# First expert block's rows: fetched by an indexed transfer instead of built by one-hot products

### What does this kernel compute?

```python
def _moe(h, w_router, b_router, w1, w3, w2):
    scores = jax.nn.sigmoid(jnp.einsum('bld,de->ble', h, w_router))
    ...                                     # best group of experts, then its top two
    _, top_e = lax.top_k(masked, TOP_K)
    top_w = jnp.take_along_axis(scores, top_e, axis=-1)
    top_w = top_w / jnp.sum(top_w, -1, keepdims=True)
    gates = jnp.sum(jax.nn.one_hot(top_e, N_EXPERTS) * top_w[..., None], axis=-2)
    a = jnp.einsum('bld,edf->blef', h, w1)
    g = jnp.einsum('bld,edf->blef', h, w3)
    hid = jax.nn.silu(a) * g * gates[..., None]
    return jnp.einsum('blef,efd->bld', hid, w2)
```

### What does the change do?

Once the lead expert is known, VectorE finds each token's slot in it (slot plus one, or none) and makes one bf16 one-hot matrix of it. Six products of one column each turn that into the lead's token index, as two bf16 parts: the row within a tile, and the tile's first row minus 4096. Adding 4096 gives a token's row for a filled slot, and 4096 for an empty one. GpSimd then gathers the rows into `lead_rows` (where tile 0 of h2 stood) and TensorE transposes them. All block gathers now have a bound of the last row and skip indices past it. The second expert's load waits for the lead's rows instead of the second block's, and the two after it no longer wait for the table, as the count of active experts is written with the list of experts.

```diff
 EPS = 1e-5
 MASKED = -1.0e30
 LEAD = 1024
+ABSENT = 4096.0
 
 RING = 8
 ITEM = 2048
...
         cos_t = const[:, C_COS:C_COS + LAT]
         sin_t = const[:, C_SIN:C_SIN + LAT]
         utri, ones, iota = constb[:, 0:P], constb[:, P:2 * P], constb[:, 2 * P:3 * P]
+        token = rt[:, 10, COLS:COLS + TILES].bitcast(BF16).rearrange("p (a t) -> p a t", a=2)
         xn = act_a
         h2 = shared[:, 0:3072].rearrange("p (t d) -> p t d", t=TILES)
         mix = tail[:, 0:TILES * D].rearrange("p (c t) -> p c t", c=8)
...
         qT = shared[:, 3072:7680].rearrange("p (c t) -> p c t", c=12)
 
         spare = v_sb[:, :, :].rearrange("p a b -> p (a b)")
-        lead_eq = spare[:, 384:384 + 2 * TILES * P].rearrange("p (c s) -> p c s", c=2 * TILES)
+        lead_eq = spare[:, 384:384 + TILES * P // 2].bitcast(BF16).rearrange("p (t s) -> p t s", t=TILES)
+        lead_rows = shared[:, 0:1024]
         xg = [spare[:, 1152:2176], shared[:, 3072:4096]]
         xT = shared[:, 1024:2048]
         hid = shared[:, 2048:2304]
...
                 lead = sp.value_load(from_block[0:1, 1:2], min_val=1, max_val=LEAD * E - 1) // LEAD + L * E
                 load_up(lead, 0)
                 load_down(lead, 0)
-                second = sp.value_load(from_block[0:1, 0:1], min_val=1, max_val=BLOCKS * DEPTH + 1) + 1
                 sp.wait_ge(who_ready, L + 1)
                 stop_here(sp, "sp")
+                sp.wait_ge(lead_in, 16 * (L + 1))
+                stop_here(sp, "sp")
                 follows = expert(L, 1)
-                with sp.If(second % 2 > 0):
-                    sp.wait_ge(xg_in[1], second // 2 * 16)
-                    stop_here(sp, "sp")
-                with sp.Else():
-                    sp.wait_ge(xg_in[0], second // 2 * 16)
-                    stop_here(sp, "sp")
                 load_up(follows, 1)
                 load_down(follows, 1)
-                sp.wait_ge(table_ready, L + 1)
-                stop_here(sp, "sp")
                 active = sp.value_load(tabu[0:1, T_ACTIVE:T_ACTIVE + 1], min_val=1, max_val=E)
                 for r in range(2, E):
                     q = r % BUFS
                     e = expert(L, r)
+                    if r == BUFS:
+                        sp.wait_ge(table_ready, L + 1)
+                        stop_here(sp, "sp")
                     if r >= BUFS:
                         used = sp.value_load(tabu[0:1, T_CODE + r - BUFS + 1:T_CODE + r - BUFS + 2],
                                              min_val=256, max_val=MOST) // 256
...
                 with pe.Else():
                     transposed(0)
 
-            def lead_rows(columns):
-
-                for k in columns:
-                    for t in range(TILES):
-                        ins = pe.matmul(psA[:, k * P:(k + 1) * P],
-                                        h2[:, t, :].rearrange("p (a k) -> p a k", k=KC)[:, :, k], lead_eq[:, t, :],
-                                        start=(t == 0), stop=(t == TILES - 1), skip_group_check=True)
-                return ins
+            def lead_tokens_T(L):
+
+                pe.wait_ge(lead_in, 16 * (L + 1))
+                for k in range(KC):
+                    ins = pe.transpose(psA[:, k * P:(k + 1) * P],
+                                       lead_rows.rearrange("p (a k) -> p a k", k=KC)[:, :, k], ident)
+                ins.then_inc(xT_full, 1)
 
             def up_full_block(i, w):
                 pe.wait_ge(xT_ready, i + 1)
...
                 with pe.If(L < DEPTH - 1):
                     first_mods(lambda j: item(L, NEXT0 + j), 1)
 
-                pe.wait_ge(constb_ready, 3)
+                pe.wait_ge(constb_ready, 5)
                 pe.wait_ge(mask_ready, L + 1)
                 claim(pe, L, "place")
                 place = bank("place")
...
                 pe.wait_ge(lead_ready, L + 1)
                 stop_here(pe, "pe")
                 rows_of_lead = pe.value_load(from_block[0:1, 1:2], min_val=1, max_val=LEAD * E - 1) % LEAD
-                pe.wait_ge(xT_ready, first)
                 pe.wait_ge(lead_slots, L + 1)
-                lead_rows(range(KC // 2))
+                claim(pe, L, "lead")
+                for t in range(TILES):
+                    for a in range(2):
+                        ins = pe.matmul(bank("lead")[:, 0:1], lead_eq[:, t, :], token[:, a, t:t + 1],
+                                        start=(t == 0 and a == 0), stop=(t == TILES - 1 and a == 1))
+                produced(ins, "lead")
                 with pe.If(L < DEPTH - 1):
                     pe.wait_ge(mod1_ready, L + 2)
                     stop_here(pe, "pe")
...
                                     where[:, n, :, :].rearrange("p a b -> p (a b)"),
                                     start=(n == 0), stop=(n == 2 * TILES - 1))
                 produced(ins, "index")
-                lead_rows(range(KC // 2, KC)).then_inc(xT_full, 1)
+                pe.wait_ge(xT_ready, first)
+                lead_tokens_T(L)
 
                 pe.wait_ge(up_in[0], L * (E // BUFS) * 16 + 16)
                 await_read(pe, L, "index")
...
             dve.tensor_copy(constb[:, 0:P], wide[:, 0:P]).then_inc(constb_ready, 1)
             dve.memset(constb[:, P:2 * P], 1.0).then_inc(constb_ready, 1)
             dve.tensor_copy(constb[:, 2 * P:3 * P], wide[:, P:2 * P]).then_inc(constb_ready, 1)
-            dve.wait_ge(constb_ready, 3)
+            for a in range(2):
+                dve.tensor_copy(token[:, a, :], const[:, C_TOK + 6 * a:C_TOK + 6 * a + TILES]).then_inc(constb_ready, 1)
+            dve.wait_ge(constb_ready, 5)
 
             with dve.Fori(0, DEPTH) as L:
                 restart()
...
                 prev = const[:, C_PREV:C_PREV + E * E].rearrange("p (a b) -> p a b", a=E)
                 num = const[:, C_NUM:C_NUM + 32]
                 steps = const[:, C_HALF:C_HALF + 6].rearrange("p (u j) -> p u j", u=1)
+                lead_pick = pair[:, 1, 0:TILES * E].rearrange("p (t e) -> p t e", t=TILES)
                 halves, place, active = (rt[:, 11, E * n:E * n + E] for n in range(3))
                 base, blocks, idle = (rt[:, 12, E * n:E * n + E] for n in range(3))
                 code, half_last, half_at = (rt[:, 15, E * n:E * n + E] for n in range(3))
...
                 link(ts(active, tokens, 0.0, float(LEAD * E), ALU.is_le, ALU.mult))
                 link(stt(place, num[:, 0:E], float(LEAD), tokens, ALU.mult, ALU.add))
                 link(tt(active, active, place, ALU.add))
-                dve.tensor_reduce(from_block[:, 1:2], active, AX.X, ALU.min).then_inc(lead_ready, 1)
+                link(dve.tensor_reduce(st[:, 20:21], active, AX.X, ALU.min))
+                link(ts(place, active, st[:, 20:21], None, ALU.is_equal))
+                dve.tensor_copy(from_block[:, 1:2], st[:, 20:21]).then_inc(lead_ready, 1)
+                link(tt(lead_pick, t16(8), rows(place, TILES), ALU.mult))
+                link(stt(lead_pick, t16(5), 1.0, lead_pick, ALU.add, ALU.mult))
+                link(dve.tensor_reduce(st[:, 21:24], lead_pick, AX.X, ALU.add))
+                dve.wait_ge(state_out, 64 * (L + 1) + 16)
+                stt(lead_eq, iota.rearrange("p (u s) -> p u s", u=1).broadcast_to([P, TILES, P]), 1.0,
+                    cols(st[:, 21:24], P), ALU.add, ALU.is_equal).then_inc(lead_slots, 1)
 
                 link(tt(grid(0, E, TILES), cols(tokens, TILES),
                         const[:, C_HALF:C_HALF + 6:2].rearrange("p (u j) -> p u j", u=1).broadcast_to([P, E, TILES]), ALU.is_gt))
                 link(dve.tensor_reduce(blocks, grid(0, E, TILES), AX.X, ALU.add))
+                await_product(dve, L, "lead")
+                read_out(ts(gidx[:, 0:1], bank("lead")[:, 0:1], ABSENT, None, ALU.add), "lead")
+                await_read(dve, L, "lead")
+                dve.sem_inc(lead_index, 1)
                 link(tt(grid(0, E, E), prev, rows(blocks, E), ALU.mult))
                 link(dve.tensor_reduce(base, grid(0, E, E), AX.X, ALU.add))
                 link(stt(v16(0).rearrange("p (t e) -> p t e", t=TILES), rows(base, TILES), float(P),
...
                 link(dve.tensor_reduce(st[:, 8:14], pair[:, 0, 0:2 * TILES * E].rearrange("p (c e) -> p c e", e=E),
                                        AX.X, ALU.add))
 
-                dve.wait_ge(state_out, 64 * (L + 1) + 16)
-                link(tt(lead_eq, cols(st[:, 8:14], P), iota.rearrange("p (u s) -> p u s", u=1).broadcast_to([P, 6, P]),
-                        ALU.is_equal))
-                tt(lead_eq[:, 0:TILES, :], lead_eq[:, 0:TILES, :], lead_eq[:, TILES:2 * TILES, :], ALU.add)\
-                    .then_inc(lead_slots, 1)
                 link(dve.tensor_copy(ridx[:, :, :].rearrange("p a t -> p (a t)"), st[:, 8:14]))
 
                 link(tt(pair[:, 0, 0:6 * (BLOCKS - 1)].rearrange("p (c b) -> p c b", c=6), cols(st[:, 8:14], BLOCKS - 1),
...
                         cols(num[:, 1:E + 1], E), ALU.is_equal))
```

(27 more changed lines are left out.)

### What did one profiled run look like?

One profiled execution on the slowest core, in us unless ns is written; L12 is line 12 of the kernel. 1 busy time (PEld: TensorE's weight loads), 2 busy tenths in 40 slices (PEclk: granted clock), 3 DMA queues, 4 the chain that ended last, 5 costly groups with the idle time before them and its releaser, 6 DMA issues.

```text
span 940.0 us, 13466 instructions
## 1 busy us (share of the span) xinstructions
PE 771.2 (82%) x4094; PEld 503.7 (54%) x4095; DVE 316.9 (34%) x737; ACT 214.3 (23%) x496; POOL 105.7 (11%) x160
## 2 busy tenths in 40 slices
PE   4899999877987799999329999988799578899900
PEld 1685555545875654545128655555488565445500
DVE  1202203553685410101083131245628660001137
ACT  0320111554000122222124001045500102222220
POOL 0410100000010111113243000000000001001020
PEclk8699999999986799999859999989999579999965
DMA  9983395597064799899384423329520479983251
GB/s 377 409 269 130 143 398 233 215 366 313 1 227 189 298 415 427 320 423 371 102 346 162 180 89 107 125 75 377 204 90 1 158 279 419 423 334 134 90 157 67
DMA packets 37747, 221.83 MB, mean 236 GB/s; under 512 B 4688, under 2 KB 5280, under 8 KB 20784
## 3 DMA queue, kind: packets, MB, share of 16 engines
q1 hardware_dynamic: 18288, 154.24, 41.2%
q0 software_dynamic: 12064, 49.37, 14.3%
q10 hardware_dynamic: 7328, 17.38, 5.1%
HBM read 193.65 MB, written 27.33 MB: 235 GB/s over the span
## 4 chain that ended last, share of the span: by engine, by line
PE 70%; DVE 10%; DMA 7%; issue 6%; ACT 3%; POOL 1%; ACTq 1%; SPq 1%; DVEq 0%; POOLq 0%
PE psum L543 20%; PE psum L681 8%; PE psum L626 7%; PE psum L540 7%; PE psum L690 6%; PE psum L707 4%; DMA big<-in_experts 3%; PE psum L494 3%; PE psum L478 3%; PE psum L718 3%; PE psum L659 2%; DMA big<-in_weights 2%; PE psum L648 2%; PE psum L672 1%; PE psum L562 1%
## 5 line engine op out<-in xcount | busy, mean ns | idle before, releaser
L543 PE MATMUL psum<-big 128*128 128x384 f32 x576 | 186.8, 486 | 0.0
L543 PEld LDWEIGHTS psum<-big 128*128 128x128 f32 x576 | 109.1, 190 | 74.8
L1607 DVE SCALAR_TENSOR_TENSOR shared<-shared,psum 128x256 f32<-128x256 f32 x28 | 11.8, 422 | 233.3 <-ACT shared L1109 233.3
L626 PE MATMUL psum<-big 128*128 128x256 f32 x384 | 83.4, 379 | 1.6 <-ACT big L1042 1.6
L626 PEld LDWEIGHTS psum<-big 128*128 128x128 f32 x384 | 72.8, 190 | 11.8 <-issue 2.0
L690 PE MATMUL psum<-big,shared 128*64 128x256 f32 x576 | 71.7, 405 | 3.7 <-ACT shared L1098 2.2
L681 PE MATMUL psum<-big,shared 128*128 128x512 f32 x160 | 72.3, 606 | 0.5 <-issue 0.2
L540 PE MATMUL psum<-big 128*128 128x256 f32 x288 | 67.8, 398 | 1.2 <-ACT big L925 1.2
L540 PEld LDWEIGHTS psum<-big 128*128 128x128 f32 x288 | 57.5, 201 | 10.4 <-ACT big L925 2.0
L690 PEld LDWEIGHTS psum<-big,shared 128*64 128x64 f32 x576 | 44.7, 146 | 26.3 <-issue 8.8
L478 PE MATMUL psum<-const,big 128*128 128x128 f32 x104 | 20.4, 321 | 41.1 <-ACT big L918 28.8
(11 more groups left out here) (246 smaller groups left out, 916.0 us busy)
## 6 DMA issues: line engine op xcount, KB each, us to landing
big<-in_weights SPq DMA_DIRECT2D x80, 1024.0 KB, 7.0
big<-in_experts SPq DMA_DIRECT2D x22, 2048.0 KB, 16.1
big<-in_experts SPq DMA_DIRECT2D x22, 1024.0 KB, 13.2
moe_rows<-ln_b POOLq DMA_DIRECT2D x3, 3584.0 KB, 26.5
moe_rows<-shared ACTq DMA_DIRECT2D x10, 512.0 KB, 4.9
moe_rows<-shared ACTq DMA_DIRECT2D x36, 128.0 KB, 7.1
ln_b<-in_ln POOLq DMA_DIRECT2D x4, 1024.0 KB, 6.5
gate_b<-mod_rows POOLq DMA_DIRECT2D x4, 1024.0 KB, 7.3
```

Source lines behind the costliest of these rows:

```text
L543: ins = pe.matmul(bank(name)[:, 0:T], w[piece][:, k, part * P:(part + 1) * P], hT[:, k, :], start=(k == 0), stop=(k == KC - 1))
L626: ins = pe.matmul(y[:, 256 * n:256 * n + 256], mix[:, k, t * P:(t + 1) * P], w[:, k, :], start=(k == 0), stop=(k == KC - 1), skip_group_ch ...
```

### How long did it take before?

| | |
|---|---|
| profiled execution, its own time | 941.68 us |
| its span | 940.0 us |
| TensorE busy | 771.2 us (82%) |
| VectorE busy | 316.9 us (34%) |
| mean granted TensorE clock | 0.909 of full speed |
| L672, lead's one-hot products, 96 in two layers | 23.9 us, 420 ns each |
| L690, half-block up products, 576 | 71.7 us, 405 ns each |
| lead's up product (L690), first layer | 3.67 us from 315.36 |
| chain that ended last | TensorE 70%, VectorE 10%, transfers 7% |

### Faster or slower?

Faster: a run takes 0.51% less time than it did.

The changed kernel takes 936.38 us (median of 12 runs, 933.1 to 942.76), the kernel before 941.83 us (median of 12, 937.28 to 945.79). The ratio of the times is 0.9949, interval 0.9925 to 0.9972: 4.8 us, or 0.5%, faster by the ratio (the medians lie 5.45 us apart).

The account below looks back on a forecast made before the run. The prediction took one-hot products before the first block, then the weight stream, to bind in turn; second-layer gains of 4 to 5 us plus 2 to 2.5 in the first gave 6 to 7.5 off 941.7: 935 us, range 928 to 941.

Parts of the forecast that it names:

- The sum, 6 to 7.5 us off: Whole kernel: the gains of both layers added together, taken off 941.7 us.
- both limits: Second layer: first the first block's one-hot products delay its up product to 768.00; later weights bind, 2.52 us wait at 805.10.
- The second load 5 us earlier: Second layer: the second expert's load goes once the list of experts is ready, near 762 instead of 767.08.
- the wait for weights ending with it: Second layer: TensorE's wait for weights at 805.10 ends 4 to 5 us earlier, from the earlier load and shorter gathers.
- Rows of a half block beside the weight load in 5 to 6 us: Second layer: the first block's row transfer takes 5 to 6 us, not 10.7, being half with empty slots skipped; lands near 760.5.
- the first term: Second layer: the first block's up product starts near 763.5 to 764 instead of 768.00, after row transfer, transposes and copy.
- the 4 to 5 us of the forecast: Second layer: the earlier start of the first block's up product, near 763.5 to 764 instead of 768.00.
- The up product at the low clock: Second layer, first block: TensorE, having been idle, runs the up product in 6.39 us, not 5.36.
- the 3 to 4 us and the 2 to 2.5 us of the forecast: First block's up product: its end gains 3 to 4 us in the second layer; the first layer gains 2 to 2.5 us.
- Shorter gathers by skipping: Second layer: skipped rows shorten the gathers behind the second expert's load; no separate size given.
- The first layer: First layer: up product starts near 310, not 315.36, and takes 6.4 us, not 3.67; gain 2 to 2.5 us.
- The other side: First two blocks' transfers take 10.7 us each, TensorE stays at low clock: about 946 us; slower was given 0.08.

### Why was the prediction right in time and half right in its steps?

The forecast was 935 us with a range of 928 to 941, more likely faster by over 0.5% than not; measured were 936.38 us and a ratio of 0.9949. The sum, 6 to 7.5 us off, was too large: 4.8 us came. That the time still fell in the range is in part luck: the range is 13 us wide for an effect of 6 to 7.5, and the steps below were off in size or cause. Whether the gain is over 0.5% the interval (0.28 to 0.75%) leaves open.

Distances below are counted from the start of the place product, six small products before the expert part of each layer; a full block is one of more than 64 tokens, and a pause is idle time of TensorE in which it waits for nothing that the profile shows.

**The cause.** Two limits stand in series in the expert part: when TensorE can start its first blocks, and how fast the weights come. Fetching the first block's rows by an indexed transfer moves the first limit by 2 us a layer; skipping empty slots takes 8.4 MB off the transfer engines and moves the second. Each alone gains almost nothing: the transfer alone took 0.9987 of the time before, the skipping alone 0.9989. Both together, with the old order of loads, gave 0.9945, which is the whole gain (0.9949 with everything). The intervals of these ratios are 0.4 to 0.5% wide, so they do not by themselves show that two parts give more than their sum; the positions do. With slow draws of the clock taken off, the last block of the two layers together starts 0.9 us later with the transfer alone, 1.3 earlier with the skipping alone and 4.1 earlier with both. The transfer alone fails because TensorE, ahead by 2 us, waits 8.5 us for weights instead of 2.5. When half of the second layer's weight bytes were left out, the transfer alone put the first full block there 1.1 us ahead of the old way and not 2.1 us behind, and the rest of the change added nothing to it. The prediction had both limits and named the weights as the later one; it added the gains as terms of one sum and did not say that neither comes alone. The early second load can stand in for the skipping in part: with it and the transfer, and no skipping, no wait for weights is left, and the last blocks start 1.8 us earlier in all; the timed ratio, 0.9983 (0.9964 to 1.0002), doesn't show a gain.

**The second load 5 us earlier, and the wait for weights ending with it.** The prediction let the load go 5 us earlier and the wait for weights before the first full block of the second layer end 4 to 5 us earlier. The load did go earlier (14.4 us after the place product, not 17.7: 3.3 us, since the first block's rows released it and not the list of experts), and the wait of 2.52 us went. But that block started only 1.9 us earlier (54.4 against 56.3), as a pause of 2.29 us stood in the place of the wait; with the early load alone, on the kernel before, the pause was 2.64 us and the block came 0.3 us earlier. As a cause this step was wrong: with the load put back behind the second block's rows, and the rest of the change kept, the ratio was 0.9945, and the first full block of the second layer started at 53.6 against 54.4 (of the first at 38.2 against 37.6). Started early, the stream meets the second block's rows on the way: they took 9.4 us, and 3.2 with the load held back.

**Rows of a half block beside the weight load in 5 to 6 us.** It was 8.5 us from issue (751.72) to TensorE's transposes (760.23), though the block is a half one; the second block's rows took 8.9 and 9.4 us, where before, without weights beside them, they took 4.6 and 4.0. This was the first term mis-sized: the up product starts 1.9 and 2.3 us earlier, not 4 to 5. The first block's own weights are the neighbour: with half of them to load, the rows were there by 5.2 us after their issue (755.65 to 760.88), and the up product started 4.6 us earlier than with the one-hot products (14.0 against 18.6, both with half the weights), about the 4 to 5 us of the forecast. The Trainium skill's page "DMA: Bandwidth & Descriptors" (SWDGE vs HWDGE vs iDMA) says that GpSimd's transfers and those of the other engines use different queues inside each transfer engine, which serves them in turn. That rows are slowed beside weights agrees with it, 8.5 us against 4.0 without weights; no run here shows the order of service.

**The up product at the low clock.** Right: 6.12 and 6.63 us, against the 3.67 and 5.36 of before, as TensorE had stood idle (granted clock 0.50 from 757.2 to 761.2). So the first block ends 0.7 us earlier in the second layer and no earlier in the first; the 3 to 4 us and the 2 to 2.5 us of the forecast were not there. Yet the clock is not what binds: with 30 idle products in the wait, the up product took 3.67 us in both layers and TensorE then stood idle 3.94 us in the second layer, in place of 0.95, and 4.14 in the first, in place of 1.64; the first full blocks came 0.5 and 0.4 us later, not earlier. The second block's up product starts 0.8 and 1.4 us earlier than before the change (28.5 and 28.8 against 29.3 and 30.2). Its rows are what TensorE waits for last there, but they don't set this alone: with the second load held back they were there early, TensorE paused 1.9 and 1.7 us instead, and the up product started at 28.3 and 28.8. What the pause is, no run shows.

**Shorter gathers by skipping.** In bytes yes; in latency for the second block's, and not for later ones, which landed after 9.8 and 11.3 us (10.7 before). The second block's rows in the second layer took 9.4 us with the skipping and 10.5 without it beside the early second load, and 3.2 and 4.3 with that load held back. With skipping undone in the whole change they held TensorE 3.0 and 2.4 us (second and first layer) instead of 1.0 and 1.6, and the ratio was 0.9983. The traces account for 1.0 and 0.3 us at the first full blocks of that run, the timing for 3.2 us; the remainder, within the scatter of the two intervals, was not settled.

**The first layer.** The profile shows none of the forecast gain at its end: the last down product ends 160.6 us after the place product before and 160.8 after. The gain was there at the first full block (37.6 against 39.1) and was lost by a full block's up product that ran 8.80 us where it took 7.11 before. That was the clock of this execution: in the run of the whole change with halved second-layer loads, whose first layer is the same code but for the split of the load instruction, all full blocks took 7.0 to 7.1 us and the last up product started at 148.9, against 150.7 before.

**The other side.** The way to 946 us, both first transfers at the full 10.7 us and a low clock through the first blocks, came about in part (8.1 to 9.4 us; the first block's up product at the low clock, the second's partly, 5.20 and 5.36 us, as before the change with 6.39 and 4.88) and cost the lead of the first block, not more.

### What carries over to other kernels?

Where two limits lie close together, each moved alone can show next to nothing (0.13% and 0.11% here) and both together the whole gain (0.55%): test parts in pairs before dropping one. A wait that is gone can leave a pause that it had hidden (2.52 us of waiting, 2.29 of pause), so read what comes up in its place. Work taken off a busy engine is worth only what the next transfer allows, 18.4 us of TensorE for 4.8 us here, so size the new transfer from one that ran beside the same stream and not from one that ran alone. In gathers, giving padding slots an index past the end and a bound is cheap (1.02 us of GpSimd per gather for 0.97 here), and takes their bytes off the streams beside it.

### What did the runs show of the hardware?

- A skipped row still makes a packet. With skipping alone GpSimd's queue had the same 12064 packets as before, but 8.46 MB less, and 2068 more packets under 512 bytes (6756 against 4688): 4.09 KB for each, one row of 4 KB turned into one small packet. The page of that run:

```profile
DMA packets 37747, 213.37 MB, mean 228 GB/s; under 512 B 6756, under 2 KB 7348, under 8 KB 20784
...
q0 software_dynamic: 12064, 40.91, 12.1%
```

- When the clock rises differs between executions of the same code: 32 products of the input projection, unchanged in all kernels, took from 7.17 to 10.1 us in the profiled executions. The Trainium skill's page "TensorE: Matmul & The Clock Gate" (The HAM clock gate) says that the number of slow products at a kernel's start varies from run to run, and these traces agree in that, with 7.17 and 10.02 us. Such draws, 1.7 and 2.9 us each, are a third and over half of what the change gains, and a pair of single profiles can't tell them from it unless distances are taken from a common mark.
- The pause of 2.29 us before the first full block stands in the changed kernel where 2.52 us of waiting for weights stood, and is put down to issue: taking that wait away alone, by the early load on the kernel before, left a pause of 2.64 us and moved the block by 0.3 us; by the skipping alone it left 2.77 us and moved it by 0.9. What it is made of was not tested.
